# Attention products in another order, a reciprocal on ScalarE, and other places for one load and some copies

### What is the reference?

```python
def _banded_attention(q, k, v, max_dist, sink):        # prompt; the sample group reads a cache besides
    ...
    s = einsum('nbqhgd,nbkhd->nbhgqk', qb, kw) * SCALE  # 128 queries x 256 keys
    p, lse = _masked_softmax(s, valid, sink)
    o = einsum('nbhgqk,nbkhd->nbqhgd', p, vw)

def _out_proj(x, oa, ob, za, zb, ga, gb, w_br_a, w_br_b, w_out, ln_g, ln_b):
    ya = oa.reshape(n, l, A_WIDTH) * silu(za)
    yb = ob.reshape(n, l, B_WIDTH) * silu(zb)
    m = sigmoid(ga) * (ya @ w_br_a) + sigmoid(gb) * (yb @ w_br_b)
    h = DN_ALPHA * x + m @ w_out
    ...                                                 # LayerNorm of h
```

### What was edited?

The products of an attention unit go out as values of the lower half, values of the upper half, sums of the lower half, sums of the upper half. The reciprocal of SFIN becomes Ln and Exp(-x) on ScalarE, and the step comes after the scores of its piece. The first token group of `xg` is loaded by GpSimd's queue at the last projection piece, not by SyncE's. The cache copies are issued in gate chunks 1 to 14, not 0 to 13. The first tile's keys and values wait for their own bias alone.

```diff
-            put(i + 3, 1.5, op="SFIN", t=samp[nm])
+            put(i + 3, 3.5, op="SFIN", t=samp[nm])
...
-    for n, i in ((0, G["A"]["p_end"] + 1), (1, G["A"]["p_end"] + 1), (4, G["A"]["p_end"] + 1), (2, len(pieces)), (3, len(pieces))):
+    put(G["A"]["p_end"], 4.5, op="XG0", t=tiles[-1])
+    for n, i in ((1, G["A"]["p_end"] + 1), (4, G["A"]["p_end"] + 1), (2, len(pieces)), (3, len(pieces))):
         put(i, 9, op="XG", n=n, t=tiles[-1])
...
-                    for h in range(2 if g["isA"] else 4):
-                        cp, e2 = divmod(h, 2)
+                    for cp in range(g["nch"]):
                         w = 512 if g["isA"] else 256
-                        rhs = pt[:, e2 * 512 + cp * w:e2 * 512 + cp * w + w]
-                        for ptile, lhs in ((p_ot, v[:, 64 * h:64 * h + 64]), (p_den, ones[:, 0:64])):
+                        for ptile, e2 in ((p_ot, 0), (p_ot, 1), (p_den, 0), (p_den, 1)):
+                            rhs = pt[:, e2 * 512 + cp * w:e2 * 512 + cp * w + w]
+                            h = 2 * cp + e2
+                            lhs = v[:, 64 * h:64 * h + 64] if ptile is p_ot else ones[:, 0:64]
                             mm = e.matmul(ptile[64 * e2:64 * e2 + 64, cp * w:cp * w + w], lhsT=lhs, rhs=rhs,
                                           start=(st["b"] == 0 and cp == 0), stop=True, skip_group_check=True)
...
+                elif op == "SFIN":
+                    D = sampDA if g["isA"] else sampDB
+                    e.wait_ge(c_fin, 64 if g["isA"] else 48)
+                    e.activation(out=D[:], in_=D[:], func=AF.Ln).then_inc(s_rec, 1)
+                    e.wait_ge(s_rec, 3 if g["isA"] else 1)
+                    e.activation(out=D[:], in_=D[:], func=AF.Exp, scale=-1.0).then_inc(s_rec, 1)
...
-                    if n < 4 and c < 14 and big:
+                    if n < 4 and 1 <= c < 15 and big:
                         bg_copy(e, big.pop(0))
...
-                            e.wait_ge(bias_in[g["gi"]], 32)
+                            e.wait_ge(bias_in[g["gi"]], 32 if g["gi"] else 16)
...
+                        if g["gi"] == 0 and t is samp_tile["B2"]:
+                            e.wait_ge(bias_in[0], 32)
...
-                    e.reciprocal(out=D[:], in_=D[:]).then_inc(s_rec, 1)
-                    e.wait_ge(s_rec, 2 if g["isA"] else 1)
+                    e.wait_ge(s_rec, 4 if g["isA"] else 2)
                     e.tensor_tensor(out=N[:], in0=N[:], in1=D[:], op=ALU.mult).then_inc(s_norm, 1)
...
+                elif op == "XG0":
+                    x_own(e, 0)
...
             if gi == 0:
+                e.wait_ge(bias_in[0], 16)
                 e.wait_ge(w_in[0][3], 16)
```

More of the change, by code:

```diff
@@ L452, in build_program @@
         bg_done = sem("bg_done")
+        s_rec, s_norm = sem("s_rec"), sem("s_norm")
         xg_in, wch_in, ya1_in, ln_in = sems("xg_in", 5), sems("wch_in", 2), sems("ya1_in", 2), sem("ln_in")
@@ L943, in dve_attention @@
                         e.tensor_tensor(out=yb[:, :, CH:], in0=N[:], in1=z[:], op=ALU.mult).then_inc(y_done, 1)
-        s_rec, s_norm = sem("s_rec"), sem("s_norm")
         r_den, r_ln, r_rec, r_num = sem("r_den"), sem("r_ln"), sem("r_rec"), sem("r_num")
```

### Where does the old version spend its time?

How to read it: one execution, slowest core, us unless ns; L and a number is a source line. 1 busy time by engine, 2 the same in 40 slices (tenths; PEclk the granted TensorE clock), 3 DMA queues, 4 the chain that set the end, 5 groups by cost and what they waited for, 6 DMA issues and landing times.

```text
span 2061.7 us, 34338 instructions; the slowest of 8 cores (2038.7 to 2061.7 us)
## 1 busy us (share of the span) xinstructions
PE 1897.4 (92%) x12004; PEld 960.2 (47%) x12166; DVE 806.9 (39%) x1362; ACT 607.8 (29%) x825; POOL 551.2 (27%) x1172
## 2 busy tenths in 40 slices
PE   4899999998899889989997789999999999989997
PEld 1344444444555545555554245445444544444443
DVE  0344455553354434554555211111111111119877
ACT  0233332223445535666665211111111111100000
POOL 3455555553334432322222011111111111100000
PEclk9999999999999999999998899999999999999999
DMA  9867799779886657765525976665666552495722
GB/s 151 147 117 136 126 160 170 136 126 181 161 163 124 129 109 175 164 161 145 164 76 138 219 177 151 157 160 122 161 167 140 140 133 45 81 263 207 269 104 82
DMA packets 73735, 305.93 MB, mean 148 GB/s; under 512 B 21728, under 2 KB 32864, under 8 KB 62560
## 3 DMA queue, kind: packets, MB, share of 16 engines
q0 software_dynamic: 29808, 122.48, 37.2%
q10 hardware_dynamic: 3584, 89.27, 16.1%
q1 hardware_dynamic: 40176, 91.99, 13.8%
HBM read 383.82 MB, written 131.60 MB: 250 GB/s over the span
## 4 chain that ended last, share of the span: by engine, by line
PE 73%; DMA 13%; ACT 5%; issue 5%; DVE 2%; POOL 2%; ACTq 0%; SPq 0%; DVEq 0%; POOLq 0%
PE p_acc L559 21%; PE p_ga L691 11%; PE p_gb L696 11%; PE p_o L731 10%; PE p_ma L707 5%; DMA cbk<-ck_b 5%; PE p_acc L581 4%; PE p_mb L712 3%; PE p_ot L637 2%; DMA ya_s<-ytile 2%; PE p_tr L607 2%; DMA xT<-xt 1%; PE p_den L637 1%; DMA m_s<-mo 1%; PE p_st L621 1%
## 5 line engine op out<-in xcount | busy, mean ns | idle before, releaser
L559 PE MATMUL p_acc<-w,xT 128*128 128x512 bf16 (+1 forms) x2708 | 623.5, 374 | 35.3 <-DMA w<-w_b2kv 18.4
L559 PEld LDWEIGHTS p_acc<-w,xT 128*128 128x128 bf16 x2800 | 256.3, 99 | 299.5 <-issue 77.3
L1037 DVE TENSOR_TENSOR tA<-p_ma,sa 128x512 f32<-128x512 f32 (+1 forms) x80 | 49.0, 612 | 551.5 <-PE p_ma L707 527.4
L691 PE MATMUL p_ga<-xg,wch 128*128 128x512 bf16 (+1 forms) x1264 | 244.7, 347 | 0.0
L696 PE MATMUL p_gb<-xg,wch 128*128 128x512 bf16 (+1 forms) x1264 | 244.7, 347 | 0.0
L731 PE MATMUL p_o<-wo,mT 128*128 128x512 bf16 x1066 | 235.7, 381 | 6.7 <-DVE hs L1049 4.7
L902 DVE TENSOR_TENSOR PT<-PT,maskt 128x1024 bf16<-128x1024 bf16 x165 | 124.1, 752 | 252.5 <-ACT PT L811 251.3
L811 ACT ACTIVATE PT<-p_st 128x1024 bf16<-128x1024 f32 x165 | 168.6, 1022 | 170.8 <-PE p_st L621 118.0
L581 PE MATMUL p_acc<-xT,w 128*128 128x256 bf16 x1536 | 190.2, 280 | 0.0
L1171 POOL TENSOR_TENSOR mo<-tA,tB 128x512 bf16<-128x512 f32 x64 | 68.0, 1062 | 419.8 <-DVE tB L1040 419.8
L731 PEld LDWEIGHTS p_o<-wo,mT 128*128 128x128 bf16 x1088 | 106.6, 98 | 135.4 <-issue 8.6
(11 more groups left out here) (118 smaller groups left out, 2031.1 us busy)
## 6 DMA issues: line engine op xcount, KB each, us to landing
sst_b<-cache_b ACTq DMA_DIRECT2D x64, 1020.0 KB, 7.9
xT<-xt POOLq DMA_DIRECT2D x73, 512.0 KB, 8.7
wch<-wch POOLq DMA_DIRECT2D x16, 1408.0 KB, 16.1
hs<-xo SPq DMA_DIRECT2D x17, 1024.0 KB, 7.8
cbk<-ck_b POOLq DMA_DIRECT2D x16, 1024.0 KB, 16.1
y<-hs SPq DMA_DIRECT2D x16, 1024.0 KB, 5.7
sst_b<-cache_b ACTq DMA_DIRECT2D x16, 1008.0 KB, 7.6
xs<-xT SPq DMA_DIRECT2D x17, 512.0 KB, 10.6
```

The source lines that it names most:

```text
L559: mm = e.matmul(p_acc[st["bank"]][:, 0:st["w"]], lhsT=xT[n % 4][:, k, :], rhs=wslot[st["slot"]][:, k, 0:st["w"]], start=(k == 0), stop=(k ...
L691: mm = e.matmul(pg[s][0][:, 0:nn], lhsT=w[:, k, :], rhs=x[:, :, k, :], start=(k == 0), stop=(k == 15))
```

### What were the times without the change?

| | |
|---|---|
| median of 3 runs (lowest to highest) | 2065.46 us (2063.48 to 2066.8) |
| the profiled execution: its time, its span | 2063.51 us, 2061.7 us |
| spans of cores 0 to 7 | 2057.7, 2042.4, 2061.7, 2039.9, 2060.1, 2038.7, 2059.0, 2040.2 us |
| TensorE busy | 1897.4 us, 92% of the span |
| VectorE, ScalarE, GpSimd busy | 806.9, 607.8, 551.2 us |
| TensorE busy from 1090 to 1205 us, granted clock there | 80.86 us, 0.82 |
| values and sums (L637), TensorE | 1,056 products |

### What was expected?

The prediction took TensorE to bound nearly the whole span. Its terms, 6 + 12 + 2 and about 1 us, summed to 21 us saved, giving 2044 us, range 2030 to 2056.

### Did it help?

The kernel needs nearly the same time, 0.47% less.

The changed kernel takes 2054.92 us (median of 6 runs, 2052.7 to 2058.83) against 2066.35 us; the ratio is 0.9953, 95% interval 0.9939 to 0.9967, some 9.7 us. The forecast was 21 us less, 2044 us. (The medians take in every run; the ratio leaves out two disturbed runs of the kernel before, at 2305 us.)

What follows compares the result with a forecast made beforehand.

Steps and rivals of the forecast that it cites:

- Copies: First gate chunk: with copies one chunk later, the ya_s store lands sooner and the 10.33 us stop goes; about 12 us.
- Reciprocal and early xg0: Hand-over from attention to gates: stops of 6.36 and 4.38 us shrink until first gate weights limit; together about 6 us.
- Order of the products: Attention units: the new product order saves 0.03 us for each of 165 units; up to 5 us, likeliest 2.
- Shorter reciprocal of B0: The reciprocal of B0 gets shorter; about 1 us gained.
- The bias wait: First tile's wait for its bias: worth nothing, since the rotation tables land later anyway.

### Why the forecast named the right stops and twice the gain

The main cause of the measured 9.7 us is the end of one stop of TensorE in the first gate chunk (the first of the 16 column chunks of the gate stage): with the cache copies held back, the last store of ya_s no longer runs beside them, and the load that reads it back goes out 2.3 us after the store instead of 25 to 34 us. One core of each pair of neighbours ends behind the other; on these four late cores, moving the copies alone took the chunk from 41.7 to 31.8 us, and the time went down by 6.4 us (ratio 0.9969, interval 0.9940 to 0.9997). The second cause is the reciprocal on ScalarE: alone it took 3.3 us off (0.9984, 0.9971 to 0.9998). The copies are the larger part by the length of the stops, 9.8 us of 14.2; by the whole time the order of the two is not settled, since with the copies put back the rest of the change still kept 7.8 us (0.9962, 0.9949 to 0.9975).

Point by point, of the forecast 21 us:

- **Copies, 12 us forecast: right in mechanism, too large in size.** The forecast was that the store of ya_s, 33.55 us beside four copies of 1 MB, would land in 15 to 20 us without them and the stop behind it go; it landed in 2.3 us, and the stop went. The chunk became 12.0 us shorter between the slowest cores of the two profiles, 9.8 us in the mean of the late cores, since the stop read on the slowest core was the longer kind (44.0 us for the chunk there, 37.3 on another late core). Putting the copies back into the changed kernel brought the chunk to 39.2 us.
- **Reciprocal and early xg0, 6 us forecast for both stops: 4.4 measured, all of it from the reciprocal.** These are the stop for a mask product of VectorE behind the reciprocal, and the stop of the first gate product for xg0, the first token group of its inputs. The forecast named the load of the first gate weights as the next limit, and that came true: TensorE stops 7.48 us for it. What it did not see is that this load was as late already: in the kernel before, too, the product started 17.6 us after the load's issue (1107.92 to 1125.50). The profile named xg as the last, but the weights had landed at 1124.67 us and xg0 at 1125.15, half a microsecond apart. So the early xg0 had nothing to give, and with its load back on SyncE's queue the kernel took no longer (0.9946 of the kernel before, against 0.9953). The reciprocal helps by two ways: the mask product no longer waits behind it, and SyncE's queue, where the store of the gated sample rows stands ahead of the store that the weights' load waits for, moves on earlier (1099.55 instead of 1104.73 us), so that the weights go out at 1105.54 instead of 1107.92, 2.4 us earlier where the forecast allowed up to 4.
- **Order of the products, 2 us forecast: nothing.** With the old order put back the kernel took 0.9943 of the kernel before, no more than with the new one. A unit's products start 3 to 4 ns closer together, 165 units, 0.6 us. The Trainium skill (TensorE: Matmul & The Clock Gate, Part 3: Packing small matmuls — row/col tiling) says that products on different column groups of the array run at the same time. The trace agrees in both orders: two products of 512 columns start within 7 ns (3 ns in the new order), the next two 0.24 us later. The same part of the Trainium skill also says that products start strictly in program order. By that the old order should have been slower; the records of the old order, where the upper half's values start before the lower half's sums, do not show it, and the measurement decides.
- **Shorter reciprocal of B0, 1 us forecast: nothing.** From the first attention unit to the 156th of 165, the stretch that holds it, the slowest cores took 1020.1 us before and 1019.9 after.
- **The bias wait, nothing forecast: nothing.** VectorE's first sum starts at 26.41 us instead of 34.77, and the first transpose still waits for the rotation tables (40.59 instead of 41.45 us); no run took this edit alone.

The step that failed is the sum itself. It took the stops of the one slowest core as the gain of the whole kernel, put 3 us on two terms that measured nothing (the order of the products, the reciprocal of B0), and subtracted nothing for what follows the stops. In the mean of the late cores the terms measured 9.8 us instead of 12, 4.4 instead of 6 and nothing instead of 3, 14.2 in all, and the spans fell by 10.7. Between the slowest cores alone, stops worth 16.0 us went and the span fell by 10.8; 1.4 us came back before the first unit and 4.0 in the output stage. Chains of waits of the kernel before and of the changed one show where those 4.0 lie, in the last store of the gate stage and the load of the residual rows behind it (start us, us, what):

```profile
1808.80 24.33 DMA m_s<-mo
...
1834.62 13.88 DMA hs<-xo
```

```profile
1794.19 25.35 DMA m_s<-mo
...
1821.03 16.95 DMA hs<-xo
```

The two are 4.1 us longer; why is not settled. In all seven kernels with a part of the change the output projection takes 213.2 to 214.5 us on the late cores, against 212.2 in the kernel before. Over 32 pairs of cores in the eight profiles its length on the late core falls with the lag behind its neighbour (correlation -0.78): at a lag of 11 us 215.5 and 216.0, at 27 us 211.3 and 211.7, at 32 us 211.5. Much of that is its first five sums, which wait for the residual rows: 16.2 to 17.4 us at lags up to 18 us, 13.7 to 14.2 at lags of 26 us and more. The Trainium skill (Trainium Architecture — The Big Picture, the hierarchy) says that two neighbouring cores share one memory stack. That fits the lag, and a change that helps the late core more than its neighbour then gives a part back; no trace here shows the memory stack and no run varied the lag alone, so this is argued and not shown. The start differs by up to 2.8 us from profile to profile (late cores 67.7 to 70.5 us in the mean), so its 1.4 us may be chance. Nor can the time be split exactly between the two causes: with the reciprocal alone, the first chunk was 36.7 us long although the copies ran as before, and the time fell by only 3.3 us.

### What carries over to other kernels?

A wait with several conditions names the one that came last, so before moving that one forward, measure from the issue to the use for each of the others: here the weights landed at almost the same time and kept the product where it was. A small store that a chain depends on should not share the DMA engines with bulk copies that could run later: the load behind a store of 128 KB waited 25 to 34 us beside up to four copies of 1 MB, and 2.3 us without them. When the slowest of several cores sets the time, price a stop by the mean over the late cores and discount it, since what one stage gains another may give back; and moving the transfers that run beside a critical load can be worth more than moving a load that only ends last: holding back two loads of xg made the first gate weights land 4 us sooner after their issue, and the kernel took 0.9928 of the kernel before (0.9910 to 0.9945) against 0.9953 (0.9939 to 0.9967).

### What did the hardware show?

- By the records, TensorE started products out of program order: in the old order, with the lower half's sums between them, the two halves' values start 7 ns apart and the sums 240 ns after the first values (133 ns in units of 256 columns), in all 165 units of every core.
- One core of each neighbouring pair runs 11 to 32 us behind the other at the start of the output projection, in each of the eight profiles, and which one it is changes from execution to execution.
- After a stop of 7.48 us the first eight products of the gate stage took 3.57 us; of the next eights of the same size one took 2.10 and one 1.90. The granted clock was 0.50 from 1122 to 1126 us, the level of 1.2 GHz, and 0.88 in the mean from 1126 to 1132, mostly that of 2.4. The stop cost some 1.7 us more than its length on these eight products alone.
